# A hybrid decoder trunk on eight cores: feed-forward unit order in half two, paired last tiles in half one, an earlier normalisation, later weights

**Profiler page.** How to read it: one execution, slowest core, us unless ns; L and a number is a source line. 1 busy time by engine, 2 the same in 40 slices (tenths; PEclk the granted TensorE clock), 3 DMA queues, 4 the chain that set the end, 5 groups by cost and what they waited for, 6 DMA issues and landing times.

```text
span 1734.1 us, 30598 instructions; the slowest of 8 cores (1719.0 to 1734.1 us)
## 1 busy us (share of the span) xinstructions
PE 1542.3 (89%) x9341; PEld 811.1 (47%) x9341; DVE 982.5 (57%) x1760; ACT 832.8 (48%) x2052; POOL 273.8 (16%) x597
## 2 busy tenths in 40 slices
PE   4869787899999976889999879999997968999996
PEld 2535454444444432334444446665455423666542
DVE  7846784756543324856653666774333468677533
ACT  3565245755533325755541266664342367666411
POOL 1300011400012100410002440001210014000022
PEclk9979866999999998999999989999999899999998
DMA  9430136365720484076662446669227721667351
GB/s 161 69 62 1 31 46 164 75 124 110 129 42 1 96 190 88 1 134 133 109 150 85 140 87 112 111 123 50 9 70 164 155 85 29 127 118 133 2 58 50
DMA packets 57703, 157.09 MB, mean 91 GB/s; under 512 B 23355, under 2 KB 23611, under 8 KB 47977
## 3 DMA queue, kind: packets, MB, share of 16 engines
q0 software_dynamic: 17888, 93.89, 31.6%
q1 hardware_dynamic: 39657, 61.26, 16.5%
HBM read 231.43 MB, written 18.07 MB: 144 GB/s over the span
## 4 chain that ended last, share of the span: by engine, by line
PE 69%; DVE 9%; DMA 9%; issue 5%; ACT 4%; POOL 2%; SPq 1%; DVEq 0%; POOLq 0%; ACTq 0%
PE bank L1004 19%; PE bank L978 17%; PE bank L983 17%; DMA arena<-gsd 3%; DMA gsd<-arena 3%; PE bank L917 3%; DMA arena<-w_gu 2%; PE bank L1213 2%; PE bank L1187 2%; PE bank L1192 2%; DVE arena L2169 1%; PE bank L1707 1%; DVE arena L829 1%; PE bank L1657 1%; PE bank L759 1%
## 5 line engine op out<-in xcount | busy, mean ns | idle before, releaser
L978 PE MATMUL bank<-arena 128*128 128x512 bf16 (+2 forms) x1760 | 347.8, 341 | 20.8 <-DMA arena<-w_gu 18.6
L983 PE MATMUL bank<-arena 128*128 128x512 bf16 (+2 forms) x1760 | 347.5, 341 | 0.0
L1004 PE MATMUL bank<-arena 128*128 128x512 bf16 (+1 forms) x1496 | 326.6, 379 | 1.8 <-issue 1.8
L1083 DVE SCALAR_TENSOR_TENSOR arena<-arena 128x512 f32<-128x512 f32 (+2 forms) x220 | 141.7, 644 | 205.4 <-ACT arena L1046 204.1
L978 PEld LDWEIGHTS bank<-arena 128*128 128x128 bf16 x1760 | 171.9, 98 | 156.8 <-issue 25.5
L983 PEld LDWEIGHTS bank<-arena 128*128 128x128 bf16 x1760 | 173.6, 99 | 138.6 <-issue 6.2
L1041 ACT COPY arena<-bank 128x512 f32<-128x512 f32 (+2 forms) x220 | 110.5, 502 | 243.3 <-PE bank L978 233.3
L1004 PEld LDWEIGHTS bank<-arena 128*128 128x128 bf16 (+1 forms) x1496 | 145.1, 97 | 175.6 <-issue 2.9
L797 DVE SCALAR_TENSOR_TENSOR arena<-arena,bank 128x512 f32<-128x512 f32 (+1 forms) x136 | 91.3, 684 | 216.5 <-PE bank L1004 200.7
L782 ACT ACTIVATE bank<-arena 128x512 f32<-128x512 f32 (+1 forms) x136 | 81.4, 599 | 222.8 <-DVE arena L797 220.3
L1046 ACT ACTIVATE arena<-bank,arena 128x512 f32<-128x512 f32 (+2 forms) x220 | 155.1, 705 | 0.0
(11 more groups left out here) (254 smaller groups left out, 1772.4 us busy)
## 6 DMA issues: line engine op xcount, KB each, us to landing
arena<-w_gu POOLq DMA_DIRECT2D x44, 1024.0 KB, 9.4
arena<-w_dn POOLq DMA_DIRECT2D x44, 512.0 KB, 12.0
arena<-gsd SPq DMA_DIRECT2D x48, 263.0 KB, 9.4
arena<-lngb SPq DMA_DIRECT2D x8, 1024.0 KB, 6.0
arena<-xp SPq DMA_DIRECT2D x16, 512.0 KB, 6.1
arena<-w_inc POOLq DMA_DIRECT2D x8, 1024.0 KB, 11.0
yp<-arena SPq DMA_DIRECT2D x16, 512.0 KB, 3.4
gsd<-arena SPq DMA_DIRECT2D x16, 263.5 KB, 10.1
```

The lines of the kernel that those rows point to most:

```text
L978: ins = pe.matmul(gb[:, :n], sv[:, k, j * 128:(j + 1) * 128], XB[:, k, c0:c0 + n], start=k == 0, stop=k == 7)
L983: ins = pe.matmul(ub[:, :n], sv[:, k, 256 + j * 128:256 + (j + 1) * 128], XB[:, k, c0:c0 + n], start=k == 0, stop=k == 7)
L1004: ins = pe.matmul(bk, HID[:, k, c:c + n], WDN[:, k, h * 512:(h + 1) * 512], start=k == 0, stop=k == NH - 1)
L1083: dve.scalar_tensor_tensor(aa[:, :p], g[:, 1:1 + p], colP(fcw + NH + hj), aa[:, :p], ALU.mult, ALU.add).then_inc(*S.tap1(st, l, r))
```

**Old kernel.**

| | before |
|---|---|
| median of 3 runs | 1741.88 us (1736.85 to 1742.31) |
| the profiled execution | 1735.6 us |
| its span on the slowest core | 1734.1 us |
| PE busy | 1542.3 us, 89% |
| DVE busy | 982.5 us, 57% |
| ACT busy | 832.8 us, 48% |
| POOL busy | 273.8 us, 16% |
| granted TensorE clock, mean of each core | 0.939 to 0.947 |
| DMA, mean over the span | 91 GB/s |

**Task.**

```python
def _even_mixer(x, ...):
    z = x @ w_in                                  # u_a, u_b, v_b, 512 columns each
    y_a, s_last = _s5(u_a, ...)
    v_n = _layer_norm(v_b, sgu_g, sgu_bn)
    y_b = u_b * _spatial_gate(v_n, sgu_w, sgu_b)
    return concatenate([y_a, y_b]) @ w_out, s_last, v_n

def _odd_mixer(x, cache, w_in, conv_w, conv_b, ln_g, ln_b, w_out):
    z = x @ w_in
    g = z[..., :D_C] * sigmoid(z[..., D_C:])
    h, new_cache = _causal_dwconv(g, cache, conv_w, conv_b)     # 31 taps
    return silu(_layer_norm(h, ln_g, ln_b)) @ w_out, new_cache

def _conv_ffn(x, cache, w_gate, w_up, conv_w, conv_b, w_down):
    gate, new_cache = _causal_dwconv(x @ w_gate, cache, conv_w, conv_b)   # 3 taps
    return (silu(gate) * (x @ w_up)) @ w_down, new_cache

for l in range(2):                                # D_MODEL 1024, D_FF 2816
    x = _layer_norm(ALPHA * x + mixer(x), ...)
    x = _layer_norm(ALPHA * x + _conv_ffn(x, ...), ...)
```

**Modification.** In half one's two mixer out-projections the last two row tiles are projected together: output half 0 of both, then output half 1 of both; their predecessor's transpose moves behind all four. In half two's feed-forwards units 0 and 1 are no longer taken together, and the transpose of the last row tile moves from behind the fourth item to behind the third. The normalisation of the second batch of `v` tiles moves ahead of two groups of setup work on ScalarE, and one gate unit moves ahead of its scale on VectorE. The loads of the odd mixer's out-projection weights (2 loads of 1 MB) wait for the convolution of channel block 4.

```diff
@@ -836,19 +836,22 @@
     def pe_project(pe, st, which, l, half, before=None):
 
         tags = row_tags(st, which, l)
+        last_two = which == "mix" and st == 0
         for tag, i, c, n in tags:
             if before:
                 before(i)
+            together = [] if last_two and i == 7 else tags[6:] if last_two and i == 6 else [(tag, i, c, n)]
             for h in range(2):
-                bk = take_bank(pe, ("p", tag, h), "rsq", (tag, h))
-                half(bk[:n, :], h, i, c, n).then_inc(*S.proj(tag, h))
+                for t2, i2, c2, n2 in together:
+                    bk = take_bank(pe, ("p", t2, h), "rsq", (t2, h))
+                    half(bk[:n2, :], h, i2, c2, n2).then_inc(*S.proj(t2, h))
             if (which, l) != ("ffn", 1) and i >= lag(which):
                 pe_turn(pe, *[(t, c2, n2) for t, _, c2, n2 in tags][i - lag(which)])
 
     def late_rows(st, which, l):
 
         tags = row_tags(st, which, l)[-lag(which):]
-        return {2 * j + 1: t for j, t in enumerate(tags)}
+        return dict(zip((1, 2) if st == 1 and which == "mix" else (1, 3), tags))
 
     def pe_late(pe, st, which, l, r):
         if r in late_rows(st, which, l):
@@ -860,8 +863,7 @@
         if r in late:
             tag, i, c, n = late[r]
             act_turn(act, tag, c, n)
-            if r + 2 in late:
-                tag, i, c, n = late[r + 2]
+            for tag, i, c, n in [late[k] for k in late if k > r][:1]:
                 act_cast(act, tag, i, n)
 
     def dve_project(dve, st, which, l, src, wait_x, between=None):
@@ -927,10 +929,10 @@
 
 
 
-    UGROUPS = [[0, 1], [2], [3], [4], [5], [6], [7], [8], [9], [10]]
+    UGROUPS = {0: [[0, 1]] + [[un] for un in range(2, 11)], 1: [[un] for un in range(11)]}
 
     def ffn_items(st):
-        return [(hj, c0, n, ti) for units in UGROUPS for (c0, n, ti) in tiles_of(st) for un in units
+        return [(hj, c0, n, ti) for units in UGROUPS[st] for (c0, n, ti) in tiles_of(st) for un in units
                 for hj in (un * 2, un * 2 + 1)]
 
     def pool_down(pool, st, l, b):
@@ -1167,6 +1169,7 @@
         pool_w(pool, ("inc", st, un), D["w_inc"][un], ("glu_b", (st, un * 2 + 1, lt)))
 
     def pool_outc(pool, st):
+        pool.wait_ge(*S.conv_mm[st, 4, 512])
         for blk in range(2):
             pool_w(pool, (("outc", st), blk), D["w_oc"][blk], ("proj", ((st, "mix", 1, ROW_LAST[st]), blk)))
 
@@ -2131,9 +2134,9 @@
         act_ue(act, 0)
         act_v_norm(act, 0, 0)
         act_setup_bm(act)
+        act_v(act, 0, 1)
         act_setup_k(act)
         act_tables(act, 0)
-        act_v(act, 0, 1)
         act_tables(act, 1)
         act_x(act, 1, 0, 9)
         for s in range(16):
@@ -2486,8 +2489,10 @@
         dve_setup_phase(dve, 1)
         dve_v_stats(dve, 0, 1)
         dve_bias(dve)
+        for u in UNITS(0)[:1]:
+            dve_gate(dve, 0, *u)
         dve_v_scale(dve, 0, 1)
-        for u in UNITS(0):
+        for u in UNITS(0)[1:]:
             dve_gate(dve, 0, *u)
         dve.wait_ge(*S.km[1])
         for i in range(2):
```

**Outcome.** About level: a run takes 0.28% less time than it did.

The changed kernel takes 1732.49 us (median of 20 runs) where the kernel before takes 1739.36 us (20 runs): a ratio of 0.9972, 95% interval 0.9959 to 0.9984, so 2.8 to 7.1 us faster, 4.9 us in the middle. The forecast was 1721 us, 20.5 us faster. In some executions the cores of one die show a lower granted clock and take longer; the ratios leave these out, while the two medians, 6.9 us apart, are of all 20 runs, and one experiment's stretches are taken on cores 4 to 7 alone for that reason.

A forecast was written before the change was run, and what follows sets the result against it. The prediction took TensorE to bound the kernel. Half two's feed-forwards 12.5 us, odd mixer 6, v norm 2 and paired tiles 0 made 20.5 us, so 1741.9 - 20.5 = 1721 us, range 1709 to 1733 us.

The forecast's parts named there:

- TensorE's waits bound the kernel: Whole kernel: TensorE bounds it, so a change pays where it shortens TensorE's waits.
- Half two's feed-forwards: Start of both: waits of 6.87 and 4.20 us plus about 2.7 us of slow clock each nearly go, 12.5 us saved.
- for the last tile's transpose, which now comes sooner: Half two's feed-forwards: 2 us left in each for this transpose, subtracted from the saving.
- four more groups of work, about 7.5 us: Half two's feed-forwards: work TensorE has before needing unit 1 when unit 0 is taken alone.
- The odd mixer's weights: Odd mixers: loading output weights later saves some 6 us per half early, perhaps 3 us lost late; net 6 us.
- the lengthened wait for the last blocks' read-back: Odd mixers: the later load starts as the last blocks are read back, lengthening their wait perhaps 3 us per half.
- way to end slower: Odd mixers: weights meet last read-backs, each convolution waits 12 us more, nothing saved early; about 1756 us; slower 0.03.
- The v norm: Setup: the 10.0 us wait goes, but ScalarE's later setup copies bring most back earlier; net 2 us saved.
- The paired tiles: Half one's out-projections: last tile but one's second half ends 1.7 us later, before unit 1's load; net 0, worst 2 us lost.

**Why the gain was a quarter of what was forecast.**

The change made the kernel 0.28% faster, 4.9 us, where 20.5 us, 1.2%, were forecast. **The cause: two of its four parts each took a wait away and put nearly the same wait back.** In the odd mixers, taking the output weights' load out of the way of the channel blocks' early round trips through DRAM saved about 9 us in each half and lengthened the wait for the last round trip by as much or more; in half two's feed-forwards, taking unit 0 alone saved the wait for unit 1's weights, but the last tile's transpose, moved ahead of the fourth group (a group is the gate and up matmuls of 128 hidden columns on one column tile), took the PSUM bank that the feed-forward's first product frees and that this group needed. With the weights' load moved behind the last read-back the kernel took 0.9807 of the time before, and with the transpose put back behind the fourth group 0.9910, against 0.9972 as changed.

Point by point:

- **TensorE's waits bound the kernel: right.** The stretches got shorter or longer with TensorE's waits in them, and with the slow matmuls behind a wait.
- **Half two's feed-forwards, forecast 12.5 us: wrong, measured 2.5 us.** That TensorE waited there for unit 1's weights was right: with only a quarter of them loaded, so that they landed sooner, and the units in their old order, these two stretches took 10.7 us less, and the kernel 10 us less. The step that failed was leaving 2 us in each "for the last tile's transpose, which now comes sooner": without the last tile's work at all the two stretches took 12.2 us less than in the changed kernel, so it cost 6 us in each. I looked at when the transpose would have its data and not at what it takes.

  The kernel takes the eight PSUM banks in turn; six are taken by three groups of gate and up and two by the transpose of the tile before, so the next takings wait for the first ones to be freed. Next in turn are the banks of group one's gate, group one's up, group two's gate and group two's up, and an up bank is free only after its group's product. With the last tile's transpose (two banks) and one of cached columns (one bank) ahead of it, the fourth group gets the last of these and has to wait for the second product; without the last tile's transpose it gets the second and waits for the first product. It started 13.5 us after the feed-forward did instead of 10.9. With 4.0 us idle in three pieces the clock fell again (the next eight matmuls at 2.72 us instead of 1.46, granted clock 0.50). With the transpose put back behind the fourth group the two stretches took 6.9 us less.

  The "four more groups of work, about 7.5 us" (two of 2.60 us and two of 1.86 us in the trace, 8.9 us) could not run without a pause in any case: even without the last tile the fourth group waited 0.9 us for a product. The Trainium skill, "PSUM — Partial Sum Buffer", specifications, gives eight banks per partition; the trace agrees: the tenth taking, in the bank that the first product frees, is the one that waits for that product.
- **The odd mixer's weights, forecast 6 us: wrong, measured 1.1 us in the profiles and nothing beyond the intervals with that part undone (0.9958 against 0.9972).** The early saving was there, about 9 us in each half where 6 were forecast. The step that failed was the lengthened wait for the last blocks' read-back, sized at 3 us per half: on each core it went from 5 to 9 us to 14.6 to 18.4 us in half one (9 to 13 us more), and from 2 to 4 us to 11.7 to 17.1 us in half two (9 to 15 us more). I had seen that the load would begin when the last block's read-back is issued, and had even named the 1 MB of the next feed-forward behind it, but only in the way to end slower and not in the sum: it is 3 MB against the read-back's 1 MB (four transfers of 263 KB). The last transfer of a read-back took 20.7 us with these on the way (19.7 to 23.3 us over the cores in half one) and 6.4 us (6.3 to 7.4) when they were issued behind it. Loads so issued left a wait of 1 to 2 us in half one and of 1 to 4 us in half two, and made the odd mixers 29.3 us shorter in sum; what this cost later was a wait for the weights on two of eight cores in half two, 5.4 and 6.9 us. The Trainium skill, "DMA: Bandwidth & Descriptors", section "Queues, rings and completion order", says that each DMA engine goes round-robin over the queues it has work for; the trace is in keeping with it, with 3.15 MB of the bulk queue and 2.77 MB of the other moved in the same 40 us, but does not show the turns themselves.
- **The v norm, forecast 2 us: right, 2.6 us** up to the first out-projection, a stretch that no other part of the change touches. The 10.0 us wait did come back as a wait of 7.4 us for the setup copies, one gate unit earlier.
- **The paired tiles (half one's last two, projected together), forecast 0 us and at worst 2 us lost: right in sum, by two effects that cancel.** Undone alone, they cost 2.1 us in layer 0 and bring 1.6 us in layer 1. Unit 1's load went out 0.8 us later in layer 0 and 1.0 us sooner in layer 1, counted from the out-projection's start, where 1.7 us later was forecast, and TensorE waited 2.6 and 2.3 us for the cast of the tile before, where it had waited about 0.5.
- **The strongest way to end slower**, 12 us more of waiting at the last read-backs in each half, named the collision that happened and nearly its size, but set against it no saving early in the mixer; some 9 us were saved there in each half, which is why the collision ended about even and not slower.

What stays open: why the wait for the last read-back grew more in half two (by 12 us in the mean of the cores) than in half one (by 10 us), for about the same early saving. That is part of why the second odd mixer got 1.7 us longer and the first 2.8 us shorter; the other part is one core, whose second odd mixer took 148 us in the one execution profiled, the others 132 to 140 us.

**What to carry to other kernels.**

A transfer that is moved out of one latency-bound exchange must be followed to where it lands: look for the next exchange that it will meet, count all the loads queued behind it, and time it by the event that ends the exchange, not by one that starts it. When buffers are taken in a fixed turn, moving an operation ahead of another also moves it ahead in the turn: list the takings in order, all users of the buffers among them, and ask which event frees the buffer that the displaced one then gets. And before a wait is booked as a gain, work out when the next condition is met: with the weights there, TensorE could run only one more group before it needed a product.

**What the runs showed of the hardware.**

- Waits much shorter than the 6.87 us before the change cost TensorE its clock, but not each time. Three waits of 0.9, 1.3 and 1.8 us, with a few small matmuls between, were followed by eight matmuls at 2.72 us instead of 1.46 us, and all 16 such starts (8 cores, 2 layers) have slow matmuls. Behind one wait of 1.85 to 2.0 us, with the transpose put back, 5 of 16 starts have them; with 1.5 to 2.0 us idle in all, with a quarter of unit 1's weights loaded, 6 of 16; behind one wait of 0.8 to 0.9 us, without the last tile's work, none.
- A transfer of 263 KB that was issued together with 3 MB on another queue took 20.7 us, and 6.4 us when these were issued behind it.
- In operations along the full row a tile of 16 rows cost ScalarE and VectorE what one of 128 rows does. In the changed kernel, core 1:

```profile
1001.95 1.28 DVE L829 SCALAR_TENSOR_TENSOR arena<-arena 128x1024 f32<-128x1024 f32 x1 [0.92 <-POOL arena L813]
...
1003.32 1.14 ACT L770 CAST arena<-arena 128x512 bf16<-128x512 f32 x2 [1.71 <-DVE arena L829]
...
1006.32 1.27 DVE L829 SCALAR_TENSOR_TENSOR arena<-arena 16x1024 f32<-16x1024 f32 x1 [1.25 <-POOL arena L813]
...
1008.49 1.13 ACT L770 CAST arena<-arena 16x512 bf16<-16x512 f32 x2
```

Only the copy back of the transposed rows, where the 16 rows are columns, was shorter (0.41 us against 1.11). With its two banks, that is how 16 rows of 1,040 could hold up the start of each of half two's feed-forwards by 6 us.
